# First norm pipelined over four engines, no barrier behind the rotary tables, three wide decay-sum matmuls, and a new order in the joint loop

### What does this kernel compute?

```python
def _rmsnorm(x, w):
    y = x * lax.rsqrt(jnp.mean(x * x, axis=-1, keepdims=True) + EPS)
    return y * w

for i in range(2):
    hdn = _rmsnorm(x, norm_w[i])
    u = hdn @ w_in[i]
    y_ssd  = _ssd_branch(u_ssd, ...)    # dt, a_cs = cumsum(dt * a) per chunk of 128, both directions; gated norm over 512
    y_diff = _diff_branch(u_diff, ...)  # rope(norm(q)), rope(norm(k)), softmax(1) - lam_full * softmax(2)
    y_na   = _na_branch(u_na, ...)
    x = x + concat(y_ssd, y_diff, y_na) @ w_out[i]
```

### What does the change do?

Five edits. In the first norm GpSimd makes the root (a multiply-add, then a power of -1/2); ScalarE keeps the square and the copy, and the copy of a tile comes two tiles behind its square; the transposes alternate between two PSUM banks. The barrier behind the rotary tables goes in both layers; in layer 0 the tables are made before the first norm's barrier. The scalar of the differential group is worked out after the projection instead of with the tables. The chunk sums of the decays are two matmuls of 256 columns and one of 512 in place of 32 of 16 and 16 of 32. In the joint loop GpSimd adds ya and yb before it makes the root of the gated norm, and ScalarE scales the normed output (yo) one pass later, behind the exponentials and ahead of the next square.

```diff
--- before.py
+++ after.py
@@ -384,7 +384,7 @@
 def hdn_sp(c, e):
     H = c.H
     e.dma_start(out=c.cst, in_=c.consts).then_inc(c.s_cst, 16)
-    e.dma_start(out=H.nwb, in_=c.norm_w[0:1, :].partition_broadcast(128)).then_inc(c.h_nw, 16)
+    e.dma_start(out=H.nwb, in_=c.norm_w[0:1, :].partition_broadcast(128)).then_inc(c.s_cst, 16)
     for tt in range(NT):
         if tt >= 4:
             e.wait_ge(c.h_hb, tt - 3)
@@ -392,39 +392,48 @@
 
 
 def hdn_pool(c, e):
+    H = c.H
     e.memset(c.epsc, EPS).then_inc(c.s_ceps, 1)
     e.memset(c.onec, 1.0).then_inc(c.s_ceps, 1)
     e.memset(c.mhalf, -0.5).then_inc(c.s_ceps, 1)
     e.memset(c.ones3, 1.0).then_inc(c.s_ceps, 1)
     for b in range(2):
         e.dma_start(out=c.Rr[b], in_=c.rind).then_inc(c.s_rind, 16)
+    e.wait_ge(c.s_ceps, 4)
+    for tt in range(NT):
+        s1 = H.ss[:, tt:tt + 1]
+        e.wait_ge(c.h_sq, tt + 1)
+        e.tensor_scalar(out=s1, in0=s1, scalar1=1.0 / DM, scalar2=EPS, op0=ALU.mult, op1=ALU.add).then_inc(c.pool_step, 1)
+        c.n_pool += 1
+        e.wait_ge(c.pool_step, c.n_pool)
+        e.tensor_tensor(out=s1, in0=s1, in1=c.mhalf, op=ALU.pow).then_inc(c.h_rs, 1)
+
+
+def hdn_bank(c, tt):
+    return c.bank(6 + tt % 2).bitcast(BF16).rearrange("p (k t) -> p k t", t=128)
 
 
 def hdn_act(c, e):
     H = c.H
     e.wait_ge(c.s_ceps, 4)
-    for tt in range(NT):
-        s1 = H.ss[:, tt:tt + 1]
-        e.wait_ge(c.h_x[tt % 4], 16 * (tt // 4 + 1))
-        e.activation(out=H.sq, in_=H.xt[tt % 4], func=AF.Square, accum_out=s1).then_inc(c.act_step, 1)
-        c.n_act += 1
-        e.wait_ge(c.act_step, c.n_act)
-        e.activation(out=s1, in_=s1, func=AF.Ln, scale=1.0 / DM, bias=c.epsc).then_inc(c.act_step, 1)
-        c.n_act += 1
-        e.wait_ge(c.act_step, c.n_act)
-        e.activation(out=s1, in_=s1, func=AF.Exp, scale=-0.5).then_inc(c.h_rs, 1)
-        e.wait_ge(c.h_tr, tt + 1)
-        e.activation(out=c.hdnT[:, :, tt * 128:(tt + 1) * 128], in_=c.psb[:, :].rearrange("p (k t) -> p k t", t=128),
-                     func=AF.Copy).then_inc(c.h_T, 1)
+    for tt in range(NT + 2):
+        if tt < NT:
+            e.wait_ge(c.h_x[tt % 4], 16 * (tt // 4 + 1))
+            if tt >= 1:
+                e.wait_ge(c.h_sq, tt)
+            e.activation(out=H.sq, in_=H.xt[tt % 4], func=AF.Square, accum_out=H.ss[:, tt:tt + 1]).then_inc(c.h_sq, 1)
+        if tt >= 2:
+            p = tt - 2
+            e.wait_ge(c.h_tr, p + 1)
+            e.activation(out=c.hdnT[:, :, p * 128:(p + 1) * 128], in_=hdn_bank(c, p), func=AF.Copy).then_inc(c.h_T, 1)
 
 
 def hdn_dve(c, e):
     H = c.H
-    e.wait_ge(c.s_cst, 16)
+    e.wait_ge(c.s_cst, 32)
     e.tensor_copy(out=c.ident, in_=c.identf).then_inc(c.s_cid, 1)
-    e.tensor_tensor(out=c.msk, in0=c.Ur, in1=c.identf, op=ALU.subtract).then_inc(c.s_msk, 1)
-    e.wait_ge(c.s_msk, 1)
-    e.wait_ge(c.h_nw, 16)
+    e.tensor_tensor(out=c.msk, in0=c.Ur, in1=c.identf, op=ALU.subtract).then_inc(c.s_cid, 1)
+    e.wait_ge(c.s_cid, 2)
     for tt in range(NT):
         e.wait_ge(c.h_rs, tt + 1)
         if tt >= 2:
@@ -438,13 +447,11 @@
     e.wait_ge(c.s_cid, 1)
     for tt in range(NT):
         e.wait_ge(c.h_hb, tt + 1)
-        if tt >= 1:
-            e.wait_ge(c.h_T, tt)
+        if tt >= 2:
+            e.wait_ge(c.h_T, tt - 1)
         for k in range(8):
-            t = e.transpose(c.psb[:, k * 128:(k + 1) * 128], H.hb[tt % 2][:, k * 128:(k + 1) * 128], c.ident)
+            t = e.transpose(hdn_bank(c, tt)[:, k, :], H.hb[tt % 2][:, k * 128:(k + 1) * 128], c.ident)
         t.then_inc(c.h_tr, 1)
-
-
 
 
 
@@ -516,7 +523,7 @@
 
 def prep_dve(c, e, P, u, rope):
     if rope:
-        e.wait_ge(c.q_tab, 9 * (u // 2) + 9)
+        e.wait_ge(c.q_tab, 9 * (u // 2) + 8)
     for tt in range(NT + 1):
         T = u * NT + tt
         p = tt - 1
@@ -602,15 +609,20 @@
     c.n_dve += 1
     e.wait_ge(c.dve_step, c.n_dve)
     e.tensor_reduce(out=D.lsc[:, 0:2], in_=D.prod, axis=AX.X, op=ALU.add).then_inc(c.q_tab, 1)
+    e.tensor_scalar(out=D.swb, in0=D.swb, scalar1=1.0 - lam_init, scalar2=None, op0=ALU.mult).then_inc(c.q_tab, 1)
+
+
+def diff_lam_dve(c, e, l):
+    D = c.D
+    lam_init = 0.8 - 0.6 * math.exp(-0.3 * l)
     e.wait_ge(c.act_lam, l + 1)
     e.tensor_tensor(out=D.lsc[:, 2:3], in0=D.lsc[:, 1:2], in1=D.lsc[:, 0:1], op=ALU.subtract).then_inc(c.dve_step, 1)
     c.n_dve += 1
     e.wait_ge(c.dve_step, c.n_dve)
     e.tensor_scalar(out=D.lsc[:, 3:4], in0=D.lsc[:, 2:3], scalar1=-lam_init, scalar2=None, op0=ALU.add).then_inc(c.q_tab, 1)
-    e.tensor_scalar(out=D.swb, in0=D.swb, scalar1=1.0 - lam_init, scalar2=None, op0=ALU.mult).then_inc(c.q_tab, 1)
-
-
-def diff_par_act(c, e, l):
+
+
+def diff_lam_act(c, e, l):
     D = c.D
     e.wait_ge(c.q_tab, 9 * l + 7)
     e.activation(out=D.lsc[:, 0:2], in_=D.lsc[:, 0:2], func=AF.Exp).then_inc(c.act_lam, 1)
@@ -964,13 +976,12 @@
                          start=(k == 0), stop=(k == 7), skip_group_check=True)
     t.then_inc(c.p_mm, 1)
     e.wait_ge(c.p_dve, step(l, DEC_DVE, "dta"))
-    for tt in range(NT):
-        e.matmul(ps[1][:, tt * 32:tt * 32 + 16], c.U, S.dta[:, tt, 0:16], skip_group_check=True)
-        t = e.matmul(ps[1][:, tt * 32 + 16:tt * 32 + 32], c.Ur, S.dta[:, tt, 16:32], skip_group_check=True)
+
+    for d in range(2):
+        t = e.matmul(ps[1][:, d * 256:(d + 1) * 256].rearrange("p (t h) -> p t h", h=16), c.U if d == 0 else c.Ur,
+                     S.dta[:, :, d * 16:(d + 1) * 16], skip_group_check=True)
     t.then_inc(c.p_mm, 1)
-    for tt in range(NT):
-        t = e.matmul(ps[2][:, tt * 32:(tt + 1) * 32], c.onesf, S.dta[:, tt, :], skip_group_check=True)
-    t.then_inc(c.p_mm, 1)
+    e.matmul(ps[2].rearrange("p (t h) -> p t h", h=32), c.onesf, S.dta).then_inc(c.p_mm, 1)
     e.wait_ge(c.p_act, step(l, DEC_ACT, "cs"))
     for q in range(4):
         if q >= 2:
@@ -1076,7 +1087,8 @@
     done("exp")
     e.activation(out=S.tmp3, in_=S.tmp3, func=AF.Ln, bias=c.onec, scale=1.0).then_inc(c.p_act, 1)
     from_pe("cs")
-    e.activation(out=S.cs, in_=ps[1].rearrange("p (t h) -> p t h", h=32), func=AF.Copy).then_inc(c.p_act, 1)
+    e.activation(out=S.cs.rearrange("p t (d h) -> p d t h", d=2), in_=ps[1].rearrange("p (d t h) -> p d t h", d=2, h=16),
+                 func=AF.Copy).then_inc(c.p_act, 1)
     from_dve("dtc")
     e.activation(out=S.v, in_=S.v, func=AF.Ln).then_inc(c.p_act, 1)
     from_pe("tot")
@@ -1658,16 +1670,17 @@
             e.wait_ge(c.m_sz[p // 2 % 2], loads(l, p // 2, 2))
             e.tensor_tensor(out=S.yy[p % 2], in0=S.yy[p % 2], in1=S.sz[p // 2 % 2][:, (p % 2) * 512:(p % 2) * 512 + 512],
                             op=ALU.mult).then_inc(c.m_yz, 1)
+        if 0 <= u < NU:
+            e.wait_ge(c.m_ya, U + 1)
+            e.wait_ge(c.m_yb, U + 1)
+            e.tensor_tensor(out=S.ya[u % 2], in0=S.ya[u % 2], in1=S.yb, op=ALU.add).then_inc(c.m_sum, 1)
+        if 0 <= p < NU:
             s1 = S.ssn[:, p % 2:p % 2 + 1]
             e.wait_ge(c.m_sq, P + 1)
             e.tensor_scalar(out=s1, in0=s1, scalar1=1.0 / 512, scalar2=EPS, op0=ALU.mult, op1=ALU.add).then_inc(c.pool_step, 1)
             c.n_pool += 1
             e.wait_ge(c.pool_step, c.n_pool)
             e.tensor_tensor(out=s1, in0=s1, in1=c.mhalf, op=ALU.pow).then_inc(c.m_rs, 1)
-        if 0 <= u < NU:
-            e.wait_ge(c.m_ya, U + 1)
-            e.wait_ge(c.m_yb, U + 1)
-            e.tensor_tensor(out=S.ya[u % 2], in0=S.ya[u % 2], in1=S.yb, op=ALU.add).then_inc(c.m_sum, 1)
 
 
 def mo_Xb(c, e, l, w):
@@ -1703,6 +1716,13 @@
         if w < NU:
             mo_exp(c, e, l, w, 0)
             mo_exp(c, e, l, w, 1)
+        p = u - 2
+        if 0 <= p < NU:
+            P = l * NU + p
+            e.wait_ge(c.m_rs, P + 1)
+            if p >= 2:
+                e.wait_ge(c.m_tr, P - 1)
+            e.activation(out=S.yo[p % 2], in_=S.yy[p % 2], func=AF.Copy, scale=S.ssn[:, p % 2:p % 2 + 1]).then_inc(c.m_yo, 1)
         tt = hdn_tile(u - 1)
         if fuse and tt is not None:
             e.wait_ge(c.o_tr, tt + 1)
@@ -1721,12 +1741,6 @@
             if tt >= 1:
                 e.wait_ge(c.o_sq, tt)
             e.activation(out=O.sqj, in_=O.ot[tt % 2], func=AF.Square, accum_out=O.ss[:, tt:tt + 1]).then_inc(c.o_sq, 1)
-        if 0 <= p < NU:
-            P = l * NU + p
-            e.wait_ge(c.m_rs, P + 1)
-            if p >= 2:
-                e.wait_ge(c.m_tr, P - 1)
-            e.activation(out=S.yo[p % 2], in_=S.yy[p % 2], func=AF.Copy, scale=S.ssn[:, p % 2:p % 2 + 1]).then_inc(c.m_yo, 1)
 
 
 def load_out(c, e, l, quarters):
@@ -1749,8 +1763,6 @@
     hdn_pe(c, e)
     barrier(c, e, n)
     for l in range(NL):
-        n += 1
-        barrier(c, e, n)
         prep_pe(c, e, c.D, 2 * l)
         n += 1
         barrier(c, e, n)
@@ -1786,12 +1798,10 @@
     hdn_act(c, e)
     barrier(c, e, n)
     for l in range(NL):
-        diff_par_act(c, e, l)
-        n += 1
-        barrier(c, e, n)
```

(18 more changed lines are left out.)

### Where does the old version spend its time?

How to read it: one execution, slowest core, us unless ns; L and a number is a source line. 1 busy time by engine, 2 the same in 40 slices (tenths; PEclk the granted TensorE clock), 3 DMA queues, 4 the chain that set the end, 5 groups by cost and what they waited for, 6 DMA issues and landing times.

```text
span 2931.7 us, 49453 instructions; the slowest of 8 cores (2917.4 to 2931.7 us)
## 1 busy us (share of the span) xinstructions
PE 2196.2 (75%) x16296; PEld 1206.8 (41%) x16432; DVE 1285.2 (44%) x1810; ACT 1487.9 (51%) x2051; POOL 931.7 (32%) x810
## 2 busy tenths in 40 slices
PE   1486999896757995358856879989788579933898
PEld 1233666444544552023322346654355436400333
DVE  1353444446752000467733534544477310024775
ACT  3334999445632432446632359983466233324553
POOL 0286101352110001556634841114422000034664
PEclk9998999995557997569987989999855589955899
DMA  8001200004202336866642030000122034387674
GB/s 178 30 1 23 44 11 11 5 1 105 82 27 24 65 113 185 290 197 199 197 104 44 1 60 11 9 11 4 50 82 70 12 31 92 132 225 253 214 237 152
DMA packets 181416, 262.42 MB, mean 90 GB/s; under 512 B 43426, under 2 KB 122274, under 8 KB 179124
## 3 DMA queue, kind: packets, MB, share of 16 engines
q1 hardware_dynamic: 130932, 227.14, 23.8%
q0 software_dynamic: 50240, 32.12, 8.5%
HBM read 215.04 MB, written 76.28 MB: 99 GB/s over the span
## 4 chain that ended last, share of the span: by engine, by line
PE 52%; POOL 10%; DVE 10%; issue 10%; DMA 8%; ACT 7%; POOLq 2%; SPq 1%; DVEq 0%; ACTq 0%; another core or an unknown queue 0%; PEldq 0%
PE psall L647 9%; PE psall L482 8%; PE psall L1136 6%; PE psall L634 5%; PE psall L1498 5%; DMA arena<-xs_d 4%; POOL arena L571 4%; PE psall L1245 4%; PE psall L787 3%; PE psall L1164 3%; POOL arena L561 2%; PE psall L806 2%; POOLq L378 2%; DVE arena L863 2%; POOL arena L1349 1%
## 5 line engine op out<-in xcount | busy, mean ns | idle before, releaser
L482 PE MATMUL psall<-arena 128*128 128x512 bf16 x1996 | 455.4, 385 | 108.8 <-SPq L378 69.0
L680 ACT ACTIVATE arena<-psall 128x1024 bf16<-128x1024 f32 x512 | 476.3, 1054 | 16.5 <-PE psall L634 15.4
L482 PEld LDWEIGHTS psall<-arena 128*128 128x128 bf16 x2048 | 199.6, 99 | 344.9 <-issue 122.3
L647 PE MATMUL psall<-arena 128*128 128x129 bf16 x4096 | 333.7, 223 | 10.0 <-DVE arena L707 5.4
L647 PEld LDWEIGHTS psall<-arena 128*128 128x128 bf16 x4096 | 236.5, 98 | 137.1 <-issue 132.5
L1498 PE MATMUL psall<-arena 128*128 128x512 bf16 x1008 | 244.4, 385 | 30.3 <-DVE arena L1585 26.1
L863 DVE TENSOR_TENSOR arena<-arena 128x640 bf16<-128x640 f32 (+1 forms) x256 | 216.6, 869 | 93.1 <-ACT arena L838 89.3
L787 PE MATMUL psall<-arena 64*128 64x128 bf16 x1216 | 174.5, 305 | 51.9 <-ACT arena L838 49.3
L838 ACT ACTIVATE arena<-psall 128x640 f32<-128x640 f32 (+1 forms) x256 | 170.9, 676 | 83.7 <-PE psall L787 55.9
L571 POOL TENSOR_TENSOR arena<-arena 128x16 f32<-128x16 f32 x64 | 208.8, 3263 | 9.8 <-POOL arena L568 0.4
L634 PE MATMUL psall<-arena 64*128 64x512 bf16 x1024 | 202.4, 388 | 7.6 <-ACT arena L680 4.7
(11 more groups left out here) (206 smaller groups left out, 3638.4 us busy)
## 6 DMA issues: line engine op xcount, KB each, us to landing
arena<-xs_d SPq DMA_DIRECT2D x92, 512.0 KB, 5.5
arena<-x SPq DMA_DIRECT2D x48, 512.0 KB, 5.9
arena<-na_tab SPq DMA_DIRECT2D x16, 1344.0 KB, 6.3
arena<-w_in POOLq DMA_DIRECT2D x20, 1024.0 KB, 25.1
xs_d<-arena SPq DMA_DIRECT2D x64, 256.0 KB, 2.4
sz_d<-arena SPq DMA_DIRECT2D x64, 256.0 KB, 2.0
s_d<-arena SPq DMA_DIRECT2D x64, 256.0 KB, 3.5
arena<-s_d SPq DMA_DIRECT2D x64, 256.0 KB, 4.9
```

The lines of the kernel that those rows point to most:

```text
L482: t = e.matmul(out, c.hdnT[:, k, tt * 128:(tt + 1) * 128], c.W8[:, k, j * 512:(j + 1) * 512], start=(k == 0), stop=(k == 7))
L647: t = e.matmul(c.bank(4 + bk)[:, off:off + 129], D.Pt[i % 3][:, a * 128:(a + 1) * 128], D.V[:, kt, h, :], start=(kt == 0 and off == 0), st ...
L680: e.activation(out=D.Pt[i % 3], in_=c.psall[:, (i % 2) * 1024:(i % 2 + 1) * 1024], func=AF.Exp).then_inc(c.a_P, 1)
```

### What were the times without the change?

| | |
|---|---|
| time, median of 3 runs | 2935.31 us (2935.0 to 2942.16) |
| the profiled execution: time, span of its slowest core | 2933.38 us, 2931.7 us |
| busy: PE, DVE, ACT, POOL | 75%, 44%, 51%, 32% |
| first slice of 40 (73 us): DMA busy, moved | 8 tenths, 178 GB/s |
| chain that ended last: PE, POOL, DVE, issue | 52%, 10%, 10%, 10% |
| mean granted TensorE clock, cores 0 to 7 | 0.833 to 0.837 |

### What was expected?

It took TensorE as the joint loops' limit and VectorE's splitting as the decays' pace. Savings of 50 + 9 + 28 + 35 = 122 us gave 2813 us, between 2785 and 2848, with a 0.96 chance of faster.

### Did it help?

Faster: a run takes 4.1% less time than it did.

The change takes 2818.07 us against 2935.31 us (medians of 3 runs each); the ratio of the means is 0.9593, with a 95% interval of 0.9571 to 0.9615: 4.1% faster. The profiled execution took 2817.68 us, its slowest core (core 7) 2816.1 us.

A forecast was written before the change was run, and what follows sets the result against it.

The forecast's parts named there:

- the joint loop: Joint loops of both layers: with GpSimd's sum first, VectorE's wait opens and TensorE limits; 25 and 10 us saved.
- The head: Start to first projection: norm done near 62 us, tables 5 us later, projection near 70; 50 us saved.
- the danger that the forecast named: Joint loop: yo ahead of the square makes each of 64 units 1.6 us longer, 2950 us; chance of slower 0.02.
- The decays: Chunk sums: 1024 columns take about 3.4 us, then VectorE's splitting sets the pace; 14 us a layer, 28 saved.
- The missing barrier in layer 1: Layer 1 projection: without the barrier, the first tile's products begin as each weight quarter lands; about 9 us saved.

### Why was the prediction right, and where its sum was not?

The forecast was 2813 us from savings of 50, 9, 28 and 35 us; 2818 was measured. The largest term is the joint loop, 44 of 118 us, and it is shown by undoing it: with the old order of the loop put back the kernel took 2860.87 us. Putting the narrow sums back cost 28 us (2846.3 us). The head saves 33.3 us and the tables' missing barrier in layer 1 saves 8.4; these two are read from the traces, and no kernel undid them.

**The joint loop: the mechanism was right, the size was too small.** The forecast said that VectorE waits for GpSimd's sum, which stands behind a root, which waits for ScalarE's square, and that with the sum first TensorE becomes the limit. Waits of the kernel before (us in total, times, longest):

```profile
DVE arena L1594 <- POOL arena L1670: 95.0, 64, 2.3
```

and of the changed kernel:

```profile
DVE arena L1606 <- POOL arena L1676: 3.6, 10, 0.4
```

The wait of 1.5 us in each of 64 units is gone, and the loops are 0.83 us a unit shorter in layer 0 and 0.55 in layer 1 (26.6 and 17.5 us over 32 units). The rest of the 1.5 us went to other waits, for TensorE above all: in layer 0 VectorE's waits for TensorE rose from 26 to 50 us. The forecast took 25 and 10 us, out of bounds of 39 and 18 set by TensorE's idle time. It had taken the loops as 230 and 200 us long; they were 264 and 227 us, and the same working gives bounds of 44 and 21. Layer 0 came to 26.6. In layer 1 most of the bound was had: TensorE idled 12.8 of 140 us there before and 3.7 of 120 after. In layer 0 TensorE is not yet the only limit: it still idles 14.0 of 130 us, with VectorE busy for 115.5 of them.

**Which of the loop's two moves did it.** With the sum first and ScalarE's order as before the kernel took 2816.0 us, as the whole change does. With ScalarE's scaling moved and the sum still behind the root it took 2891.1 us, worse than with neither move (2860.87). So the danger that the forecast named, the scaling ahead of the square, is real: 30 us here. But it needs the square on the cycle, and the sum's move takes it off. ScalarE's wait of 117.3 us for the root, in the kernel with its old order and the sum first, is a wait that costs nothing.

**The decays: right.** The forecast was 28 us, the traces show 28.3, the undone kernel 28. In the kernel before, 48 small fp32 matmuls took about 0.43 us each, whether of 16 columns or of 32, so the price was by the matmul and not by the column. Each has its own load of a 128 x 128 matrix. TensorE's weight loads were busy 21.2 of 24 us there, at a granted clock of 0.50, the 1.2 GHz level (columns: busy PE, PEld, DVE, ACT, POOL, PEclk, DMA share, GB/s):

```profile
874.00:898.00 24.00, 21.46 (x101) 21.23 (x102) 6.33 (x15) 1.71 (x3) 0.00 (x0) 0.50 0.00 0
```

A load took 0.333 us (line L969 of the kernel before), beside 0.374 us for its matmul of 16 columns. TensorE's matmuls were busy for 21.5 us of the same 24, so the traces do not say which of the two, load or matmul, set the 0.43 us. The three wide matmuls took 3.75 us from their first start to their last end; the forecast had 3.4. Behind them the chain runs through VectorE's splitting for about 5 us, as forecast. The Trainium skill ("TensorE: Matmul & The Clock Gate", section "Weight-path perf modes — Fast Weight Load (FWL) and DoubleRow") says that the fast weight load is off for fp32. The traces agree in direction: fp32 loads of 128 x 128 took 0.333 us here, and bf16 loads of that size 0.136 us on average in the first projections of layer 1 of the changed kernel, at the same granted clock of 0.50.

**The head: the step that failed.** The forecast had x tiles at 3 us each, tables 5 us behind the norm, and the projection at 70 us. It starts at 85.9. The norm itself was done earlier than forecast: on the slowest core its last copy ended at 55.1 us, where the forecast had 62. (ScalarE's own two steps add up to 35 us over 16 tiles; the forecast took 40, and they spread over 38.5.) The tables ended at 71.1 us, 16 us behind it and not 5, because their last parameter landed only at 65.1. What the projection then still waited for were the weights. Two things were left out.

The first is the place of the weight loads in GpSimd's program. They stand behind the function that now holds the 16 roots, so their first issue moves from 3 us to 51 us, and the barrier then waits 33.4 us for GpSimd's queue. With the loads put ahead of the roots the projection starts at 80.3 us, and the time is 2816.9 us; 5.6 us of the head hang on this order, too few for the runs to tell this time from the 2818.07 us of the change.

The second is the DMA engines. Loading x, weights and parameters took packets worth 68 us of all 16 engines in the kernel before, 73 us with the weights first and 77 us in the changed kernel. At a share of 1 that is 68 to 77 us of loading, before any work behind it. With the weights first the engines are full until 70 us, and the tables, 6 us of VectorE, stand behind the last parameter. Loading the parameters early as well did not help (81.4 us), because x tiles then wait for them. Three orders gave 80 to 86 us; the packet time is no strict floor, since it differs by 9 us among three orders of the same loads and the engines' share rose to 1.15 in a window. An x tile took 5.5 us from issue to landing (median) with the weights behind, 8.6 with them alongside. The Trainium skill ("DMA: Bandwidth & Descriptors", section "Queues, rings and completion order") says that each DMA engine serves its queues in turn, packet by packet. The two landing times agree with such a sharing; the turns themselves are not seen in these traces. Whether another split of the loads would go below 80 us was not tried.

**The missing barrier in layer 1: right.** The forecast was that the projection starts as each quarter of the weights lands, worth 9 us; it was 8.4. The four quarters' products start at 1467.8, 1474.8, 1480.7 and 1485.8 us, each as its quarter lands. The last quarter lands 36.4 us behind its issue, so most of the old wait was the load itself.

That the total came within 5 us is luck: the head's 17 us too much stood against 9 too little in the loops and 4 us in all the other stretches. Those stretches came to between 2021 and 2028 us in the traces of the kernel before, the changed one and the six made from it, so the 4 us are within what they vary by.

### What carries over to other kernels?

Where an in-order engine makes a short result that another engine waits for each pass, put it ahead of work that waits for a third engine: here that alone gave 44 us, while ScalarE's wait for the short result, which grew from 71 to 117 us where its order stayed as before, cost nothing. Before a loop is put into an engine's program, look at what stands behind it there, DMA issues above all. Before a head of loads is forecast, take the queues' share times the window as a first estimate of what the loads need: 56.7% of 120 us would have said 68 us, which leaves no room for a start at 70 with work behind the loads. It is an estimate and no floor.

### What did the runs show of the hardware?

In two places of these traces a barrier's drain on GpSimd did not end with the issue of its DMAs, but when the last of them had landed. In the first stage of the changed kernel the last of four weight loads was issued at 53.9 us and landed 32.3 us later, at 86.2; the barrier's wait ended at 86.46. In layer 1 of the kernel before the last was issued at 1526.0 us and landed 36.8 us later, at 1562.8; the wait ended at 1563.05. The loads of the changed kernel (nanoseconds of an issue, first and last start in us, then us from issue to landing):

```profile
L462 POOL DMA_DIRECT2D arena<-w_in x4: 898/908/961, 51.2 to 53.9; - x4
...
DMA to landing us min/median/max: 15.6/24.8/32.3
```

And the weight loads, with no x beside them, kept the engines' share at 1.11 to 1.15 with only 156 to 161 GB/s moved (60 to 80 us), while x alone moved 222 and 236 GB/s at 0.75 and 0.87 (20 to 40 us). The weight loads read fp32 and write bf16, and the 1 MB that the trace gives for each is what it writes. Two of these windows, on the slowest core of the changed kernel:

```profile
30.00:40.00 10.00, 4.31 (x35) 3.09 (x32) 5.57 (x5) 8.67 (x15) 3.82 (x8) 1.00 0.87 236
...
70.00:80.00 10.00, 0.00 (x0) 0.00 (x0) 0.99 (x4) 0.00 (x0) 0.00 (x0) 1.00 1.15 161
```
